# Mixer of a two-block network: score products over all 128 rows, one fused add-and-maximum, and every convolution tap on VectorE

## What was changed

- **Taps.** ScalarE's and GpSimd's part (PRODUCTS, `A_TAPS`, `V_TAPS`) is gone. VectorE does all 31 taps and the 4 of the second convolution, with the second one's bias in its first tap. `split_lo` now comes before every third tap, `qk_lo` of tiles 8, 9 and 10 before taps 19, 22 and 25, and the 4 taps of the second convolution go before taps 14 to 17.
- **Scores.** The low key parts get a buffer of 128 rows for each key head whose other half GpSimd clears, and the product of line 2035 runs over all 128 rows.
- **Outputs.** Each product of line 2059 takes the values of both key heads, 128 columns; `normalised` reads the half that belongs to its head.
- **Maxima.** Two additions and two reductions become four instructions, each of which adds the bias and gives the maximum as well. A copy puts the head's sink in a column of its own.
- **Distance rows.** The product gives 128 rows, each head 16 times. VectorE first widens the table, the mask has 128 rows, and one DMA stores from 128 partitions what eight DMAs stored from one partition each.

```diff
@@ DistanceRows
     def stores(self, sp):
         sp.wait_ge(self.ready, 1)
-        for h in range(QH):
-            sp.dma_start(self.rows[h:h + 1, :, :], self.by_dist[h:h + 1, :].unsqueeze(1).to_broadcast([1, P, DIST])).then_inc(self.stored, 16)
+        sp.dma_start(self.rows.rearrange("h (g r) w -> (h g) r w", g=P // QH), self.by_dist.unsqueeze(1).to_broadcast([P, QH, DIST])).then_inc(self.stored, 16)
     def tensor(self, pe):
-        pe.wait_ge(self.loaded, 48)
-        self.nc.tensor.matmul(self.PS[0:QH, 7, 0:DIST], self.relb[:, :], self.bucket_hot[:, :], start=True, stop=True).then_inc(self.product, 1)
+        pe.wait_ge(self.widened, 1)
+        self.nc.tensor.matmul(self.PS[:, 7, 0:DIST], self.wide, self.bucket_hot, start=True, stop=True).then_inc(self.product, 1)
     def vector(self, dve):
+        dve.wait_ge(self.loaded, 48)
+        self.nc.vector.tensor_copy(self.wide.rearrange("p (h g) -> p h g", h=QH), self.relb.unsqueeze(2).to_broadcast([32, QH, P // QH])).then_inc(self.widened, 1)
         dve.wait_ge(self.product, 1)
...
@@ mixer, GpSimd
+                    pool.drain()
+                    for p in range(2):
+                        nc.gpsimd.memset(k_lo[own[1 - p], p, :].bitcast(f32), 0.0)
                     pool.drain().then_inc(m["pads_set"], 1)
-                    for k, (first, _, acc, _, _) in enumerate(PRODUCTS):
...
@@ mixer, VectorE, projection
-                    for k in range(V_TAPS):
-                        if k % 2 == 1 and 6 + k // 2 < N_MIN:
-                            split_lo(T(6 + k // 2))
-                        if k in (14, 16, 18):
-                            qk_lo(8 + (k - 14) // 2)
+                    for k in range(CONV_K):
+                        if k % 3 == 1 and 6 + k // 3 < N_MIN:
+                            split_lo(T(6 + k // 3))
+                        if k in (19, 22, 25):
+                            qk_lo(8 + (k - 19) // 3)
+                        if 14 <= k < 14 + LRU_K:
...
-                    dve.wait_ge(m["tap_added"], len(PRODUCTS) * (l + 1))
-                    V.tensor_tensor(conv[:, :, :], conv[:, :, :], th[:, :, :], ALU.add)
...
@@ mixer, TensorE, attention
-                            last = nc.tensor.matmul(out, q_parts[own[p], u, rows], k_lo[own[p], keys], start=False, stop=b % 2 == 1, skip_group_check=True)
+                            last = nc.tensor.matmul(out, q_parts[:, u, rows], k_lo[:, p, keys], start=False, stop=b % 2 == 1, skip_group_check=True)
...
-                                last = nc.tensor.matmul(PS[:, 6 + u % 2, b * HD:(b + 1) * HD], pT[:, u % 2, j, b, :], vt[:, b - 1 + j, u % 2 * HD:(u % 2 + 1) * HD],
+                                last = nc.tensor.matmul(PS[:, 6 + u % 2, b * P:(b + 1) * P], pT[:, u % 2, j, b, :], vt[:, b - 1 + j, :],
@@ mixer, VectorE, maxima
-                        V.tensor_tensor(pr[:, 0, P:], sc[:, 0, P:], bias_tab[:, u, P:], ALU.add)
-                        V.tensor_tensor(pr[:, 1:, :], sc[:, 1:, :], bias_tab[:, u:u + 1, :].to_broadcast([P, TB - 1, BAND]), ALU.add)
+                        V.tensor_copy(row_sink[:, u % 2:u % 2 + 1], sink_l[:, u:u + 1])
+                        for b in range(TB):
+                            k0 = P if b == 0 else 0
+                            V.tensor_tensor_reduce(pr[:, b, k0:], sc[:, b, k0:], bias_tab[:, u, k0:], 1.0, NEG, ALU.add, ALU.max, mx[:, b:b + 1])
                         dve.drain().then_inc(m["scores_read"], 1)
-                        V.tensor_reduce(mx[:, 0:1], pr[:, 0, P:], AX.X, ALU.max)
-                        V.tensor_reduce(mx[:, 1:], pr[:, 1:, :], AX.X, ALU.max)
...
```

More of the change, by code:

```diff
@@ L87, in __init__ @@
         self.bucket_hot, self.relb = room[0:32, 0, 0:DIST], room[0:32, 0, DIST:DIST + QH]
-        self.mask, self.by_dist = room[0:QH, 0, HALF:HALF + DIST], room[0:QH, 1, 0:DIST]
-        self.loaded, self.product, self.ready, self.stored = [sem("dist_" + n) for n in ("loaded", "product", "ready", "stored")]
+        self.mask, self.by_dist = room[:, 0, HALF:HALF + DIST], room[:, 1, 0:DIST]
+        self.wide = room[0:32, 1, HALF:HALF + P]
+        self.loaded, self.widened, self.product, self.ready, self.stored = [sem("dist_" + n) for n in ("loaded", "widened", "product", "ready", "stored")]
@@ L107, in vector @@
         dve.wait_ge(self.product, 1)
-        self.nc.vector.tensor_tensor(self.by_dist[:, :], self.PS[0:QH, 7, 0:DIST], self.mask[:, :], ALU.add).then_inc(self.ready, 1)
+        self.nc.vector.tensor_tensor(self.by_dist, self.PS[:, 7, 0:DIST], self.mask, ALU.add).then_inc(self.ready, 1)
     def table(self):
@@ L1821, in mixer @@
             TAPS, CB, CG, CNB, LT, LB, BA, BX, LAM = 0, 31, 32, 33, 34, 38, 39, 40, 41
-            A_TAPS = 9
-            V_TAPS = CONV_K - A_TAPS
-            PRODUCTS = sorted([(k == 0, 4 + k, th, glu, V_TAPS + k) for k in range(A_TAPS)] + [(k == 0, 9 + k, xc, xb, k) for k in range(LRU_K)], key=lambda p: p[1])
             with nc.Block() as block:
@@ L1849, in _ @@
                     nc.gpsimd.memset(xb[:, :, 0:LRU_K - 1], 0.0)
+                    pool.drain()
+                    for p in range(2):
+                        nc.gpsimd.memset(k_lo[own[1 - p], p, :].bitcast(f32), 0.0)
                     pool.drain().then_inc(m["pads_set"], 1)
-                    for k, (first, _, acc, _, _) in enumerate(PRODUCTS):
-                        if not first:
-                            pool.wait_ge(m["tap_made"], len(PRODUCTS) * l + k + 1)
-                            nc.gpsimd.tensor_tensor(acc[:, :, :], acc[:, :, :], (sq, r_g)[k % 2][:, :, :], ALU.add)
-                        pool.drain().then_inc(m["tap_added"], 1)
                 @block.tensor
@@ L1918, in _ @@
                             nc.scalar.activation(lamc[:, :, 3], lamc[:, :, 2], ACT.Ln).then_inc(m["chain_b"], 1)
-                        for k, (first, at, acc, src, tap) in enumerate(PRODUCTS):
-                            if at != n:
-                                continue
-                            if k == 0:
-                                act.wait_ge(m["glu_ready"], l + 1)
-                            if k >= 2:
-                                act.wait_ge(m["tap_added"], len(PRODUCTS) * l + k - 1)
-                            into = acc if first else (sq, r_g)[k % 2]
-                            column = (TAPS if src is glu else LT) + tap
-                            for ch in range(2):
-                                last = nc.scalar.activation(into[:, ch, :], src[:, ch, tap:tap + SEQ], ACT.Copy, scale=small[:, ch, column:column + 1])
-                            last.then_inc(m["tap_made"], 1)
                     act.wait_ge(w_used, T(N_COLS).plus(1))
@@ L1986, in qk_lo @@
                             else:
-                                last = V.tensor_tensor(k_lo[own[p], :], ps[own[p], :], k_hi[own[p], p, :].bitcast(f32), ALU.subtract)
+                                last = V.tensor_tensor(k_lo[own[p], p, :], ps[own[p], :], k_hi[own[p], p, :].bitcast(f32), ALU.subtract)
                         last.then_inc(m["q_lo"], 1)
-                    for k in range(V_TAPS):
-                        if k % 2 == 1 and 6 + k // 2 < N_MIN:
-                            split_lo(T(6 + k // 2))
-                        if k in (14, 16, 18):
-                            qk_lo(8 + (k - 14) // 2)
+                    for k in range(CONV_K):
[4 more added lines that the diff above has]
+                        if 14 <= k < 14 + LRU_K:
+                            tap = k - 14
+                            if tap == 0:
+                                dve.wait_ge(m["evac"], l * N_MIN + 6)
+                            for ch in range(2):
+                                if tap == 0:
+                                    V.tensor_scalar(xc[:, ch, :], xb[:, ch, 0:SEQ], small[:, ch, LT:LT + 1], small[:, ch, LB:LB + 1], ALU.mult, ALU.add)
+                                else:
+                                    V.scalar_tensor_tensor(xc[:, ch, :], xb[:, ch, tap:tap + SEQ], small[:, ch, LT + tap:LT + tap + 1], xc[:, ch, :], ALU.mult, ALU.add)
                         for ch in range(2):
@@ L2001, in _ @@
                     qk_lo(12)
-                    dve.wait_ge(m["tap_added"], len(PRODUCTS) * (l + 1))
-                    V.tensor_tensor(conv[:, :, :], conv[:, :, :], th[:, :, :], ALU.add)
-                    for ch in range(2):
-                        V.tensor_scalar(xc[:, ch, :], xc[:, ch, :], small[:, ch, LB:LB + 1], None, ALU.add)
             U = l * QH
```

20 lines of the change are left out of this document (10 added, 10 removed).

## The program it belongs to

```python
def _mixer(x, w_in, ...):                       # x: 512 tokens x 1024
    u = x @ w_in
    u_conv, u_lru, q, k, v = jnp.split(u, [512, 1024, 1536, 1664], axis=-1)
    y_conv = silu(layernorm(causal_conv_31(a * sigmoid(gate)) + bias))   # a, gate = split(u_conv)
    xb     = causal_conv_4(xb) + conv_b                                  # xb, gb = split(u_lru)
    y_lru  = linear_recurrence(gates(xb), xb) * gelu(gb)
    y_attn = _swa(q, k, v, band_bias, valid, sinks)
    return concatenate([y_conv, y_lru, y_attn]) @ w_out

def _swa(...):        # 8 query heads of 64, 2 key heads, blocks of 128 queries against 256 keys
    s = einsum(qb, kb) * 64 ** -0.5 + band_bias           # bias by distance, from a table rel_bias
    s = where(valid, s, -1e30)
    p = softmax(concatenate([s, sink], -1))[..., :-1]     # one sink value per head joins the softmax
    o = einsum(p, vb)
```

## Where the time went without the edit

| stretch of the profiled execution | length, us | PE busy, us | DVE busy, us | granted clock |
|---|---|---|---|---|
| whole span | 2945.5 | 2621.8 | 1405.2 | 0.921 |
| first block's attention, 293 to 360 | 67 | 55.28 | 39.41 | 0.92 |
| layer 1, projection from the first tap, 1295 to 1356 | 61 | 57.61 | 56.52 | 0.97 |
| its end, 1356 to 1369 | 13 | 0.00 | 11.90 | 0.54 |
| layer 1, attention, 1369 to 1453 | 84 | 72.99 | 56.82 | 0.58 |

### Its profile

How to read it: one execution, slowest core, us unless ns; L and a number is a source line. 1 busy time by engine, 2 the same in 40 slices (tenths; PEclk the granted TensorE clock), 3 DMA queues, 4 the chain that set the end, 5 groups by cost and what they waited for, 6 DMA issues and landing times. The chain is left out here.

```text
span 2945.5 us, 33687 instructions
## 1 busy us (share of the span) xinstructions
PE 2621.8 (89%) x11442; PEld 2103.4 (71%) x11442; DVE 1405.2 (48%) x1715; ACT 1191.3 (40%) x1545; POOL 447.9 (15%) x265
## 2 busy tenths in 40 slices
PE   8896864999949999987889999799999888899997
PEld 2575753777738887765768878688878667688785
DVE  1346533899953332368643332433323686443324
ACT  0325431788834442264444441244422544344411
POOL 0051001466620000014103000000000141030000
PEclk9998985999979999997699999899999975999998
DMA  9463665899942332230023332233322300233322
GB/s 374 167 194 136 26 247 192 318 397 396 397 145 87 100 93 93 86 103 29 28 80 100 93 100 86 74 99 94 98 86 93 103 29 22 85 93 100 93 86 93
DMA packets 337728, 391.34 MB, mean 133 GB/s; under 512 B 16042, under 2 KB 228434, under 8 KB 337637
## 3 DMA queue, kind: packets, MB, share of 16 engines
q1 hardware_dynamic: 325456, 348.04, 37.0%
q0 software_dynamic: 9024, 33.03, 3.1%
q10 hardware_dynamic: 3156, 9.10, 0.8%
HBM read 355.96 MB, written 41.95 MB: 135 GB/s over the span
## 5 line engine op out<-in xcount | busy, mean ns | idle before, releaser
L1478 DVE TENSOR_TENSOR w_part_lo<-w_raw,w_part_hi 128x1024 fp32r<-128x1024 f32 x308 | 394.0, 1280 | 945.5 <-ACT w_part_hi L1474 943.7
L1474 ACT ACTIVATE w_part_hi<-w_raw 128x1024 fp32r<-128x1024 f32 x308 | 326.5, 1061 | 948.3 <-PE PS L1484 945.0
L1482 PE MATMUL PS<-xT_hi,w_part_hi 128*128 128x512 f32 x1616 | 635.0, 393 | 26.0 <-DVE xT_lo L1690 13.6
L1483 PE MATMUL PS<-xT_lo,w_part_hi 128*128 128x512 f32 x1616 | 631.1, 391 | 0.0
L1484 PE MATMUL PS<-xT_hi,w_part_lo 128*128 128x512 f32 x1616 | 631.1, 391 | 0.0
L1482 PEld LDWEIGHTS PS<-xT_hi,w_part_hi 128*128 128x128 f32 x1616 | 304.7, 189 | 103.5 <-DVE xT_lo L1690 20.7
L1484 PEld LDWEIGHTS PS<-xT_hi,w_part_lo 128*128 128x128 f32 x1616 | 304.6, 188 | 63.7
L1483 PEld LDWEIGHTS PS<-xT_lo,w_part_hi 128*128 128x128 f32 x1616 | 304.8, 189 | 62.0
L1482 PE MATMUL PS<-w_part_hi,h_hi 128*128 128x512 f32 x704 | 281.8, 400 | 12.8 <-DVE hsum L1698 12.8
L1483 PE MATMUL PS<-w_part_lo,h_hi 128*128 128x512 f32 x704 | 281.2, 399 | 0.0
L1484 PE MATMUL PS<-w_part_hi,h_lo 128*128 128x512 f32 x704 | 281.0, 399 | 0.0
(11 more groups left out here) (426 smaller groups left out, 4170.8 us busy)
## 6 DMA issues: line engine op xcount, KB each, us to landing
expert_w_raw<-in_w SPq DMA_DIRECT2D x170, 512.0 KB, 6.4
w_raw<-in_ffn_w_gate SPq DMA_DIRECT2D x88, 512.0 KB, 3.8
w_raw<-in_ffn_w_up SPq DMA_DIRECT2D x88, 512.0 KB, 3.8
w_raw<-in_ffn_w_down SPq DMA_DIRECT2D x88, 512.0 KB, 3.3
w_raw<-in_w_in SPq DMA_DIRECT2D x56, 512.0 KB, 3.8
wada<-in_w_ada SPq DMA_DIRECT2D x12, 2048.0 KB, 19.8
w_raw<-in_w SPq DMA_DIRECT2D x34, 512.0 KB, 5.7
w_raw<-in_w_out SPq DMA_DIRECT2D x24, 512.0 KB, 3.7
```

The lines of the kernel that those rows point to most:

```text
L1474: nc.scalar.activation(whi[:, t.slot, :], raw[:, t.slot, :], ACT.Copy).then_inc(w_hi, 1)
L1478: nc.vector.tensor_tensor(wlo[:, t.slot, :], raw[:, t.slot, :], whi[:, t.slot, :].bitcast(f32), ALU.subtract).then_inc(w_lo, 1)
L1482: nc.tensor.matmul(out, a[0][a_at], b[0][b_at], start=first, stop=False)
L1483: nc.tensor.matmul(out, a[0][a_at], b[1][b_at], start=False, stop=False)
```

## A guess before measuring

VectorE's taps, stretched by GpSimd, bound the projection; VectorE bounds attention's earlier heads, TensorE the later. 2 x (4.2 + 15) - 1 = 37.4 us saved; from 2952.6 that gives 2915.2, stated as 2914, range 2898 to 2937.

## Timing with the edit

Faster: a run takes 1.7% less time than it did.

The changed kernel takes 2902.4 us (median of 4 runs, 2896.8 to 2904.3), the kernel before 2950.4 (median of 4 runs, 2945.2 to 2956.7). The ratio is 0.983, with a 95% interval of 0.981 to 0.986: 48 us less, where 37.4 were forecast. The profiled execution took 2903.4 us, with a span of 2901.0 in place of 2945.5, and its mean granted clock is 0.939 in place of 0.921.

The account below looks back on a forecast made before the run.

Parts of the forecast that it names:

- Projection, 4.2 a layer: Mixer's projection stage: moving all taps to VectorE saves 4.2 us a layer, bounds -1.7 and 4.7.
- The taps' price of 1.51: Projection on VectorE: each of 30 taps costs 1.51 us, drain included, 45.3 us in all.
- rival of a late TensorE: Projection: a 4.3 us wait before T(12) brings the lower clock to T(12) and T(13); 2927 us in all, chance 0.1.
- Attention, 15 a layer: Mixer's attention stage: saves 15 us a layer, taken between 10.1 at the lower clock and 17.6 at full clock.
- the two cases: Attention's clock: TensorE at full clock saves 17.6 us a layer, at the lower clock 10.1.
- The chain at full clock: Attention: start-to-end sequence of the heads' steps with new prices, ending at 1435.3 where it now ends at 1453.
- The maxima's price of 2.17: Attention on VectorE: one head's maxima cost 2.17 us instead of 3.14, saving 1.0 a head where VectorE bounds.
- Scores and outputs: Attention on TensorE: a head's scores fall from 2.4 to 0.9 us at full clock; wider outputs cost at most 0.2.
- Contention of the copy, half of 0 to 1.2: Attention: GpSimd may hold the added copy 0 to 1.2 us in each of heads 1 to 3; half taken.
- Distance rows, 1.0 lost: First block's start: larger mask, copy and hand-over cost 0.5 to 1.6 us, 1.0 taken; fewer stores give nothing.
- full clock and no held copies: Rival for both mixers: attention saves 19.4 and projection 4.7 us a layer, 47 in all, 2905 us; chance 0.09.
- slower rival: Projection: tap stretch is not GpSimd's, 103 instead of 73.4 us from first tap; 31 us slower, 2983; chance 0.03.

## Afterwards

### Why the prediction was right, point by point

- *Projection, 4.2 a layer.* Measured 4.3 and 4.4. The taps' price of 1.51 held, TensorE's stand was 3.92 us (4.3 forecast), and T(13) stayed hidden in both layers. The rival of a late TensorE fell: slow products appear only in the first part of T(12).
- *Attention, 15 a layer.* Measured 14.8. The clock came out between the two cases, as I had taken it, with 0.87, 0.87, 0.66, 0.88, 0.88 over the stretches. But 15 was a choice between 10.1 and 17.6 and not a sum, so that it came within 0.2 is in part luck. The chain at full clock would have ended 66.3 us after the stage's start by the prediction's table; 69.5 were measured. Set to the same start, maxima(4) ended some 3.7 us ahead of that table and maxima(7) level with it (1427.0 in its times). The loss of 3 us came in the outputs behind them: the last 28, two heads' worth, took 4.9 us with a granted clock of 0.50 from 1422 to 1424 us, where the table has 1.7. The maxima's price of 2.17 held.
- *Scores and outputs.* The unit prices held: 0.12 and 0.21 us for a score product, 0.31 where rows alternate, nothing for the wider outputs. What they are worth did not follow from them. Undone alone, the scores cost 2.7 and -0.8 us, the outputs 3.7 and 0.2; undone together 8.4 and 12.5. Of the single ones only the two of layer 1 lie clear of the 1.4 us by which unaltered layers differ. The prediction left it to a sum per head at one clock or the other, and the granted clock moves with what is left of TensorE's work.
- *Contention of the copy, half of 0 to 1.2.* It is nothing: 0.10 to 0.15 us in all heads. The rule of the Trainium skill (SBUF — State Buffer, Who interferes with whom) that I weighed against the copy doesn't bite here; the same section says that an instruction of VectorE with one SBUF input, outside the two-port modes, doesn't contend and one with two does. The trace agrees with that for the fused instruction with one input in PSUM (0.27 for 128 columns) and for the product of two SBUF inputs (2.05 in place of 1.23). The copy (0.14) fits it if it runs outside those modes, which no row shows.
- *Distance rows, 1.0 lost.* This is the step that failed. Its start was right in kind: 1.5 us (range 0.5 to 1.6). But "the eight stores that become one end before the attention does: nothing" was wrong by 10.3 us. It asked only whether the stores' end is waited for. It didn't ask what else passes through the DMA engines that they fill, and it took no account of the 8.82 us of "issue" on TensorE that stand in the trace of before.
- *The total.* 39.1 from the mixers and 8.8 from the first block make 47.9, as the medians have it (48.0), but the profiled executions lie 44.5 apart in span, so this agreement is partly chance. Without the 9.8 us by which the first block went past its forecast the median would be some 2912, beside the 2914 forecast; that the range holds with them too is owed to the room below, which was meant for a full clock. That the rival "full clock and no held copies" named 47 too is chance: its copies are not held, but its clock and its 64.8 us of attention did not come. The slower rival's terms add up to 104 from the first tap, not 103; nothing hangs on it.

### What to carry to other kernels

Read every idle time of "issue" on a busy engine before pricing an edit, and ask of each slow transfer which other queues it keeps from the DMA engines, the code's own among them. Spread a broadcast store over many source partitions. Where two engines take turns as the bound, price the edits together: undone alone each cost between nothing and 7 us, and all three together gave 14.8.

### What the runs showed of the hardware

- TensorE stopped for 8.8, 12.5 and 16.2 us before the same product of three kernels while eight stores of one source partition each kept the DMA engines at 0.7 to 0.9; in each, a packet of an instruction queue came 2 to 3 us before the stop's end. The Trainium skill (Runtime: NRT & Kernel Launch, Instruction fetch mechanics) has instruction fetch as hidden behind the issue of instructions; if the stop is a wait for code, as I read these times, it was not hidden here.
- 1.5 MB stored from 8 partitions went at some 28 GB/s in eight transfers and 50 in one, from 128 partitions at some 380 in one. A packet of 1536 bytes took 789, 227 and 67 ns in the median.
- The granted clock of one program's two layers can differ: 0.50 and 0.74 in the same stretch of attention with outputs of 64 columns.
